# Score, value and gating matmuls placed on halves of the matrix array, without zero-padding

## The diff under test

Keys and values are stored once, without zeros. `scores` computes both key/value heads of a block and head group together: the head of `ty` 0 lies on partitions 0 to 63 and that of `ty` 1 on 64 to 127, so that successive matmuls contract over 64 rows each, on alternate row halves, into two PSUM banks. `pv` computes all of a block's value matmuls, alternating between outputs on partitions 0 to 63 and 64 to 127, and then the gating matmuls with 64 columns of weights each, likewise; it runs one block late. The bias of the gating becomes one operation, as do the copies of keys and of values out of PSUM. The scheduler's estimate of each new group carries 0.15 us more than its streaming.

```diff
 NCV = 78
 HEAD_PERM = [0, 4, 1, 5, 2, 6, 3, 7]
 MASKV = -1.0e30
-NFRONT = 6
 FILLS = 2
-SKEW = 2
+GROUPS = ((0,), (1,))
 NWS = 4
 NMS = 2
 
...
         FW = sb("FW", [128, NWS, 2048], BF16)
         MW = sb("MW", [128, NMS, 2048], BF16)
         QT = sb("QT", [128, 4, HT], BF16)
-        KP = sb("KP", [128, 2, HT + 128], BF16)
-        VP = sb("VP", [128, 10, 2, 128], BF16)
+        KP = sb("KP", [128, HT + 128], BF16)
+        VP = sb("VP", [128, 10, 128], BF16)
         GUT = sb("GUT", [128, 2, HT], BF16)
         GVN = sb("GVN", [128, 9, 256], BF16)
         PTt = sb("PTt", [128, 1, 16 + MXT], F32)
...
                 P.add("pool", [I("dma_start", out=masks[:], in_=masks_d)], 1.0, wr=[rmk], sem=P.new_dma_sem(), nbytes=131072, after=after)
                 P.add("dve", [I("tensor_scalar", out=nsink[:], in0=cvec[:, 62:78], scalar1=-1.0, scalar2=None, op0=ALU.mult)],
                       0.2, rd=[rcv], wr=[rcb])
-                P.add("dve", [I("memset", KP[64:128, 0, :], 0.0), I("memset", KP[0:64, 1, :], 0.0),
-                              I("memset", VP[:, :, 0, 64:128], 0.0), I("memset", VP[:, :, 1, 0:64], 0.0)], 3.0, wr=[rcb])
 
         def cv(col, n=1):
             return cvec[:, col:col + n]
...
             def k_tile(w, a0, a1):
                 g, N = zmm(w, 0, a0, a0 * 128, a1)
                 x0, x1 = (a0 - base) * 128, (a1 - base) * 128
-                P.add("act", [lambda e, hh=hh: e.activation(out=KP[hh * 64:(hh + 1) * 64, hh, x0:x1],
-                                                            in_=gb(g)[hh * 64:(hh + 1) * 64, 0:N], func=AF.Copy) for hh in range(2)],
-                      2 * t_act(N), rd=[g, rcb], wr=rs(rKP, *range(a0 - base, a1 - base)))
+                P.add("act", [lambda e: e.activation(out=KP[:, x0:x1], in_=gb(g)[:, 0:N], func=AF.Copy)],
+                      t_act(N), rd=[g], wr=rs(rKP, *range(a0 - base, a1 - base)))
 
             def v_block(w, b):
                 g = pG.new()
                 P.add("pe", [mm(lambda: gb(g)[:, 0:128], lambda k=k: H[:, k, b * 128:(b + 1) * 128],
                                 lambda k=k: MW[:, w.i, 1024 + k * 128:1024 + (k + 1) * 128], k == 0, k == 7) for k in range(8)],
                       t_mm(*[128] * 8), rd=[w] + hr(b, b + 1), wr=[g])
-                P.add("dve", [lambda e, hh=hh: e.tensor_copy(out=VP[:, b - base, hh, hh * 64:(hh + 1) * 64],
-                                                             in_=gb(g)[:, hh * 64:(hh + 1) * 64]) for hh in range(2)],
-                      2 * t_dve(64), rd=[g, rcb], wr=rs(rVP, b - base))
+                P.add("dve", [lambda e: e.tensor_copy(out=VP[:, b - base, :], in_=gb(g)[:, 0:128])],
+                      t_dve(128), rd=[g], wr=rs(rVP, b - base))
 
             def q_tile(w, o, c, a0, a1):
                 g, N = zmm(w, o, a0, a0 * 128, a1)
...
                                                      func=AF.Copy, scale=cv(56 + l * 2 + c))],
                       t_act(no, 1), rd=[g, rc], wr=[r for b in range(o0, a1) for r in yr(b, 6 + c, 7 + c)])
 
-            def unit(b, ty, gi, pt):
+            def scores(b, gis):
                 q0, q1 = (b - ob0) * 128, (b - ob0 + 1) * 128
                 k0, k1 = (b - base - 1) * 128, (b - base + 1) * 128
-                s, E, pm, sm = pG.new(), pE.new(), pPm.new(), psm.new()
+                ss = {(gi, ty): pG.new() for gi in gis for ty in range(2)}
+                rq = rs(rQ, *[(2 * gi + i, b - base) for gi in gis for i in range(2)])
+                P.add("pe", [mm(lambda gi=gi, ty=ty, i=i: gb(ss[gi, ty])[:, i * 256:(i + 1) * 256],
+                                lambda gi=gi, ty=ty, i=i: QT[ty * 64:(ty + 1) * 64, 2 * gi + i, q0:q1],
+                                lambda ty=ty: KP[ty * 64:(ty + 1) * 64, k0:k1], True, True)
+                             for gi in gis for i in range(2) for ty in range(2)],
+                      0.15 + t_mm(*[256] * (2 * len(gis))), rd=rq + rs(rKP, b - base - 1, b - base), wr=list(ss.values()))
+                return ss
+
+            def unit(b, ty, gi, pt, s):
+                E, pm, sm = pE.new(), pPm.new(), psm.new()
 
                 def half(kb):
                     return gb(s).rearrange("p (i k) -> p i k", i=2)[:, :, kb * 128:(kb + 1) * 128]
...
                     return masks[:, a0:a0 + 128].unsqueeze(1).broadcast_to([128, 2, 128])
 
                 sc = l * 8 + gi * 4 + ty * 2
-                P.add("pe", [mm(lambda i=i: gb(s)[:, i * 256:(i + 1) * 256], lambda i=i: QT[:, 2 * gi + i, q0:q1],
-                                lambda: KP[:, ty, k0:k1], True, True) for i in range(2)],
-                      t_mm(256, 256), rd=rs(rQ, (2 * gi, b - base), (2 * gi + 1, b - base)) + rs(rKP, b - base - 1, b - base), wr=[s])
                 P.add("dve", [lambda e: e.copy_predicated(out=half(1), mask=wide(0).bitcast(mybir.dt.uint16), data=half(0))],
                       t_dve(256), rd=[rmk], wr=[s])
                 if b == OWNB:
...
                 P.add("pool", [lambda e, kb=kb: e.tensor_tensor(out=PTs[:, pt.i, 2 * kb:2 * kb + 2, :], in0=PTs[:, pt.i, 2:4, :], in1=wide(256 + kb * 128), op=ALU.mult)
                                for kb in range(2)], 2 * t_pool(256), rd=[rmk], wr=[pt], lag=2.5)
 
-            def pv(b, gi, pts, o):
-                P.add("pe", [mm(lambda: gb(o)[:, gi * 256:(gi + 1) * 256], lambda ty=ty, kb=kb: VP[:, b - base - 1 + kb, ty, :],
-                                lambda ty=ty, kb=kb: PTs[:, pts[ty].i, 2 * kb:2 * kb + 2, :].rearrange("p i q -> p (i q)"),
-                                ty == 0 and kb == 0, ty == 1 and kb == 1) for ty in range(2) for kb in range(2)],
-                      t_mm(*[256] * 4), rd=pts + rs(rVP, b - base - 1, b - base), wr=[o], lag=0.5)
-                if gi == 1:
-                    P.add("act", [lambda e: e.activation(out=H[:, 0:4, b * 128:(b + 1) * 128],
-                                                         in_=gb(o).rearrange("p (c q) -> p c q", c=4), func=AF.Copy)],
-                          t_act(512), rd=[o], wr=yr(b, 0, 4))
-                    gmlp(b)
-
-            def gmlp(b):
+            def pv(b, pts):
                 q0, q1 = (b - ob0) * 128, (b - ob0 + 1) * 128
-                g, tg = pG.new(), ptg.new()
-                P.add("pe", [mm(lambda h=h: gb(g)[:, h * 128:(h + 1) * 128], lambda h=h: GVN[:, b - ob0, (h // 2) * 128:(h // 2 + 1) * 128],
-                                lambda h=h: WT[:, h * 128:(h + 1) * 128], True, True) for h in range(4)],
-                      t_mm(*[128] * 4), rd=rs(rGV, b - ob0) + [rWT], wr=[g])
-
-                def bias(hh):
-                    P.add("dve", [lambda e: e.tensor_tensor(
-                        out=tgb[hh * 64:(hh + 1) * 64, tg.i, :].rearrange("p (c q) -> p c q", c=2),
-                        in0=gb(g)[hh * 64:(hh + 1) * 64, :].rearrange("p (c h q) -> p c h q", c=2, h=2)[:, :, hh, :],
-                        in1=biasB[hh * 64:(hh + 1) * 64, :].rearrange("p (c q) -> p c q", c=2), op=ALU.add)],
-                          t_dve(256), rd=[g, rbias], wr=[tg])
-
-                bias(0)
-                bias(1)
+                o, g, tg = pG.new(), pG.new(), ptg.new()
+                ins = [mm(lambda gi=gi, ty=ty: gb(o)[ty * 64:(ty + 1) * 64, gi * 256:(gi + 1) * 256],
+                          lambda ty=ty, kb=kb: VP[:, b - base - 1 + kb, ty * 64:(ty + 1) * 64],
+                          lambda gi=gi, ty=ty, kb=kb: PTs[:, pts[gi, ty].i, 2 * kb:2 * kb + 2, :].rearrange("p i q -> p (i q)"),
+                          kb == 0, kb == 1) for gi in range(2) for kb in range(2) for ty in range(2)]
+                ins += [mm(lambda h=h: gb(g)[(h % 2) * 64:(h % 2 + 1) * 64, (h // 2) * 128:(h // 2 + 1) * 128],
+                           lambda h=h: GVN[:, b - ob0, h * 64:(h + 1) * 64],
+                           lambda h=h: WT[:, h * 128:(h + 1) * 128], True, True) for h in range(4)]
+                P.add("pe", ins, 0.15 + t_mm(256, 256, 256, 256, 128, 128),
+                      rd=list(pts.values()) + rs(rVP, b - base - 1, b - base) + rs(rGV, b - ob0) + [rWT], wr=[o, g], lag=0.5)
+                P.add("act", [lambda e: e.activation(out=H[:, 0:4, b * 128:(b + 1) * 128],
+                                                     in_=gb(o).rearrange("p (c q) -> p c q", c=4), func=AF.Copy)],
+                      t_act(512), rd=[o], wr=yr(b, 0, 4))
+                P.add("dve", [lambda e: e.tensor_tensor(out=tgb[:, tg.i, :], in0=gb(g)[:, 0:256], in1=biasB[:], op=ALU.add)],
+                      t_dve(256), rd=[g, rbias], wr=[tg])
                 P.add("pool", [lambda e: e.tensor_tensor(out=H[:, 4:6, b * 128:(b + 1) * 128], in0=tgb[:, tg.i, :].rearrange("p (c q) -> p c q", c=2),
                                                          in1=GUT[:, 0:2, q0:q1], op=ALU.mult)],
                       t_pool(256), rd=[tg] + rs(rGU, (0, b - base), (1, b - base)), wr=yr(b, 4, 6))
...
             norm_half(zb0, zb1, l * 24 + 8)
             if not first:
```

(36 more changed lines are left out.)

## What the kernel has to compute

```python
def sliding_window_attention(q, k, v, sinks):      # 8 query heads, 2 key/value heads, head dim 64
    ...
    scores = jnp.einsum('bnqgrd,bnkgd->bngrqk', qb, kb).astype(jnp.float32) * ATTN_SCALE
    ...                                            # band of 128, block 128 against 256 keys
    m = jnp.maximum(jnp.max(scores, axis=-1, keepdims=True), sink)
    p = jnp.exp(scores - m)
    p = p / (jnp.sum(p, axis=-1, keepdims=True) + jnp.exp(sink - m))
    o = jnp.einsum('bngrqk,bnkgd->bnqgrd', p.astype(v.dtype), vb)
    return o.reshape(b, s, ATTN_WIDTH)

def chunked_spatial_gating(u, v, v_norm, w_s, bias):   # 4 heads of 64, chunk 128
    ...
    f = jnp.einsum('hij,bcjhd->bcihd', w, vc) + bias.T[None, None, :, :, None]
    return u * f.reshape(b, s, GMLP_WIDTH)
```

## The kernel as it stood

| | |
|---|---|
| time, median of 3 runs | 2390.56 us (2390.24 to 2392.16) |
| profiled execution, span of its slowest core | 2389.9 us |
| spans of the 8 cores | 2377.9 to 2389.9 us |
| TensorE matmul busy | 2330.7 us, 98% of the span, 13592 matmuls |
| VectorE busy | 1395.2 us, 58% |
| ScalarE busy | 771.3 us, 32% |
| GpSimd busy | 762.5 us, 32% |
| chain that ended last: share of TensorE | 90% |
| granted TensorE clock of that core | 0.996 |

### One profiled run, no edit

The page is one execution under the profiler, slowest core; times in us unless marked ns, Lnnn a source line. Parts: engine busy times, 40 slices in busy tenths (PEclk is TensorE's granted clock), DMA queues, the critical chain, the costliest instruction groups (busy, mean ns, idle before and its releaser), DMA issues.

```text
span 2389.9 us, 43159 instructions; the slowest of 8 cores (2377.9 to 2389.9 us)
## 1 busy us (share of the span) xinstructions
PE 2330.7 (98%) x13592; PEld 1307.3 (55%) x13592; DVE 1395.2 (58%) x2817; ACT 771.3 (32%) x1743; POOL 762.5 (32%) x1062
## 2 busy tenths in 40 slices
PE   6999999999999999999999999999999999999997
PEld 3566666655555445566665666554454644544444
DVE  5633366867556785733346333758867478576335
ACT  4311255323255333411123111453333633242113
POOL 1300124653224563300022001336633256432111
PEclk9999999999999999999999999999999999999999
DMA  8544434444435444444434344445444444347443
GB/s 213 98 69 69 67 64 75 70 65 80 67 65 86 78 77 78 73 73 65 71 60 72 63 67 67 72 83 84 76 79 75 78 82 77 64 76 150 78 78 93
DMA packets 111581, 189.76 MB, mean 79 GB/s; under 512 B 44288, under 2 KB 78208, under 8 KB 110720
## 3 DMA queue, kind: packets, MB, share of 16 engines
q0 software_dynamic: 66640, 159.93, 42.2%
q1 hardware_dynamic: 44720, 27.08, 4.3%
HBM read 329.83 MB, written 8.39 MB: 142 GB/s over the span
## 4 chain that ended last, share of the span: by engine, by line
PE 90%; DVE 3%; issue 2%; DMA 2%; POOL 2%; ACT 1%; DVEq 0%; POOLq 0%; ACTq 0%; SPq 0%
PE PS L469 90%; DMA s_PTs<-s_Pm 1%; DMA s_FW<-wgu 1%; POOL s_accb L550 1%; POOL s_PTs L850 0%; DMA s_X<-xT 0%; DVE s_smb L835 0%; DVE s_dT L790 0%; DVE s_smb L843 0%; DVE s_X L624 0%; ACT s_sqb L527 0%; ACT s_Eb L839 0%; DVE s_X L570 0%; DVE PS L828 0%; DVE s_stm L608 0%
## 5 line engine op out<-in xcount | busy, mean ns | idle before, releaser
L469 PE MATMUL PS<-s_H,s_FW 128*128 128x384 bf16 (+1 forms) x7040 | 1329.5, 348 | 7.3 <-DMA s_FW<-wgu 5.1
L469 PEld LDWEIGHTS PS<-s_H,s_FW 128*128 128x128 bf16 x7040 | 688.0, 98 | 594.0 <-issue 14.3
L469 PE MATMUL PS<-s_aT,s_FW 128*128 128x384 bf16 (+3 forms) x3600 | 668.8, 344 | 4.8 <-DVE s_X L624 2.5
L611 DVE TENSOR_TENSOR s_aT<-s_stm,PS 128x384 bf16<-128x384 f32 (+1 forms) x440 | 266.3, 606 | 494.4 <-PE PS L469 476.8
L469 PEld LDWEIGHTS PS<-s_aT,s_FW 128*128 128x128 bf16 x3600 | 349.0, 98 | 293.0 <-issue 12.5
L624 DVE SCALAR_TENSOR_TENSOR s_X<-PS,s_X 128x384 f32<-128x384 f32 (+3 forms) x656 | 388.0, 597 | 185.4 <-PE PS L469 183.3
L603 ACT ACTIVATE s_stm<-PS 128x384 f32<-128x384 f32 (+1 forms) x242 | 123.4, 510 | 698.5 <-PE PS L469 693.8
L640 POOL DMA_DIRECT2D s_FW<-wdn x128 | 93.6, 731 | 542.1 <-PE PS L469 539.8
L469 PE MATMUL PS<-s_H,s_MW 128*128 128x384 bf16 (+2 forms) x1632 | 254.4, 313 | 0.0
L632 POOL DMA_DIRECT2D s_FW<-wgu x176 | 98.8, 561 | 478.8 <-PE PS L469 457.2
L527 ACT ACTIVATE s_sqb<-s_X 128x768 bf16<-128x768 f32 (+2 forms) x172 | 132.4, 789 | 248.9 <-DVE s_X L624 118.5
(11 more groups left out here) (76 smaller groups left out, 1221.4 us busy)
## 6 DMA issues: line engine op xcount, KB each, us to landing
s_FW<-wgu POOLq DMA_DIRECT2D x176, 512.0 KB, 5.8
s_FW<-wdn POOLq DMA_DIRECT2D x64, 384.0 KB, 5.0
s_FW<-wdn POOLq DMA_DIRECT2D x64, 320.0 KB, 4.5
s_MW<-win POOLq DMA_DIRECT2D x24, 512.0 KB, 6.1
s_MW<-wout POOLq DMA_DIRECT2D x16, 512.0 KB, 6.2
s_X<-xT SPq DMA_DIRECT2D x5, 1536.0 KB, 19.1
out<-s_X SPq DMA_DIRECT2D x6, 768.0 KB, 3.9
out<-s_X SPq DMA_DIRECT2D x6, 512.0 KB, 4.7
```

Of the source, the lines that this page charges most:

```text
L469: return lambda e: e.matmul(out(), lhsT=lhsT(), rhs=rhs(), start=start, stop=stop)
L611: P.add("dve", [lambda e: e.tensor_tensor(out=aT[:, j, l0:l1], in0=stm[:, s.i, 0:NT], in1=fb(u)[:, 0:NT], op=ALU.mult)], t_dve(NT), rd=[s, ...
```

## Measured

Change in run time: -0.47%.

The changed kernel takes 2378.3 us (2377.54 and 2379.13) where the kernel before takes 2390.4 us: ratio 0.9953, 95% interval 0.9935 to 0.9972, faster by half a per cent. The profiled execution took 2377.54 us itself; its cores spanned 2367.8 to 2376.0 us, against 2377.9 to 2389.9 us before.

A forecast was written before the change was run, and what follows sets the result against it. TensorE, busy 293.36 of the 300 us of a mixer stretch, was taken as the bound. Saving 32.4 us of streams less 16.2 for emptying leaves 16.2: 2390.6 - 16.2 + 3 of waits = about 2377 us, range 2362 to 2396.

The forecast's parts named there:

- Two halves pass at once, and 32.4 us of streams go: Score, value and gating matmuls on TensorE: 64.8 us of streams; two on different array halves at once save 32.4 us.
- The array empties once for each group, 0.164 us, 16.2 us in all: Change of array shape on TensorE: 99 score and value-and-gating groups each cost 0.164 us, 16.2 us together.
- The strongest objection: Array empties entering and leaving each group, 32.5 us; two-bank groups double 14 us of waits; about 2404 us; slower 0.19.
- All of this time lies on the path: TensorE in the mixer: all 64.8 us of score, value and gating streams count toward the kernel's time.
- Groups that take two banks at once add 3 us of waits: New groups take two of four PSUM banks at once, where TensorE already waits 8.8 and 5.2 us; estimated 3 us more.
- The smaller work of VectorE, ScalarE and GpSimd buys nothing directly: These three engines lose small operations, claimed to give no direct gain in time.

## Review

### Why the prediction was right, and what it mis-sized

The forecast was 2377 us with a range of 2362 to 2396 us; the kernel takes 2378.3 us. The main cause is that matmuls on two halves of the array run at the same time. With the same instructions in the same order, all on one half, the kernel took 2400.8 us; with halves replaced by full matmuls 2386.8 us; with both halves in use 2378.3 us. About 8.4 of the 12 us are the halves, and 3.5 to 5 us come from the rebuilt order of the work. Two terms of the sum were off, each by some 6 us or more, and they nearly cancelled: that the forecast came within 1.3 us is partly luck.

- *Two halves pass at once, and 32.4 us of streams go.* Right. Four score matmuls follow one another at two streams' length, and eight value matmuls take 0.46 us where eight full ones take 0.87.
- *The array empties once for each group, 0.164 us, 16.2 us in all.* Right in sum, not in kind. There is a gap on the way in, 0.098 us, and another on the way out, 0.095 us. The strongest objection had said that both ways are paid, and they are, but at 0.193 us together and not 0.33. There are 81 such stretches and not 99, since 11 pairs of score groups stand side by side and seven score groups directly behind a value and gating group, with one gap of 0.1 us between: 81 times 0.193 and 7 times 0.1 are 16.3 us. That changing the shape has this price was shown by one more change there and back in each of the 66 score groups, which added 0.242 us to each, the inserted matmul of 64 columns included. The Trainium skill's page TensorEngine Tiling (Array Packing), section Key Properties, says that a change of tiling mode drains TensorE; the trace agrees, with 0.098 and 0.095 us.
- *All of this time lies on the path.* This step failed in size. Between full and half matmuls in the same order TensorE's groups became 14.9 us shorter, and only 8.4 us reached the time. Over six cores with complete records the pauses of TensorE above 0.15 us were 45.3 us on average with full matmuls, 48.4 us with halves and 41.7 us with all on one half. So some 3 us went into longer waits, if one profiled execution of each, with cores that differ by 5 to 7 us, may be trusted that far; that the quicker array then waits for VectorE, ScalarE and the transposes fits the waits seen but was not tested. A further 2.3 us lie between the median and the slowest core: the median core gained 10.7 us (2381.6 to 2370.9), the slowest 8.4. About 1 us stays unexplained. A part was lost as well wherever array time was added: of 16.0 us 9.4 reached the slowest core and 12.3 the median core, of 32.2 us 22.5 and 25.4.
- *Groups that take two banks at once add 3 us of waits.* No such loss showed: the pauses of TensorE were 48.9 us on average before and 48.4 after, and the new order as a whole saved time. With all matmuls at full size it took 2386.8 us, and 2385.8 us (ratio to before 0.9978, 0.9968 to 0.9988) with the copies of keys and values and the bias doubled again as before, against 2390.2 and 2390.9 us for the old order. On the median core the order is worth only 0.6 to 2.1 us; the rest is that the slowest core stands nearer to the others. The 8.8 us for which TensorE had waited for the exponentials do not appear in it. Which part of the order does this, the value groups one block late, the paired banks or the other places of the fill-in work, stays open.
- *The smaller work of VectorE, ScalarE and GpSimd buys nothing directly.* Right as far as it was tried: giving the copies and the bias back to VectorE and ScalarE did not make the kernel slower (2385.8 us with them, 2386.8 without). Those of GpSimd were not given back.

### What to carry to other kernels

Two half-array matmuls at once halve the streaming, but each stretch of them pays 0.193 us for changing the shape and back: four 256-column matmuls save almost nothing (0.423 for 0.439 us), eight save 0.24 us, and a group of eight with four of 128 columns behind them 0.33 us (0.768 for 1.099), so collect them before changing shape. Pay attention to which half a matmul uses, and less to strict alternation. When a program rebuilds its order from estimated durations, separate the new order from the new operation by running the old operation in the new order; here it was 3.5 to 5 of 12 us. And look at the median core beside the slowest: on it the new order was worth 0.6 to 2.1 us and the halves 10.7.

### What was not expected of the hardware

Matmuls need not alternate between halves in the program: with four for one half and then four for the other, the second start came 14 ns after the first, and the kernel took 2377.2 us against 2378.3. With all eight value matmuls on one half no 256-column start came less than 108 ns after the one before it, so the matmul that started at 14 ns must be the first of the second four, ahead of three that stand before it in the program. How far ahead TensorE reaches was not tried beyond four.

The price of a change of shape is the same to row halves (the scores) and to column halves (values and gating) within 0.005 us: 0.098 and 0.096 us in front, 0.095 and 0.099 behind. The weights of the column halves load more slowly, half the columns in 109 ns, against 98 ns for the full 128 before; those of the row halves take 94 ns (durations are minimum, median and maximum):

```profile
L469 PEld LDWEIGHTS PS<-s_PTs,s_VP x264: 95/98/98, 414.8 to 2050.3; 128*128 128x128 bf16 x132
L468 PEld LDWEIGHTS PS<-s_PTs,s_VP x264: 106/109/111, 425.9 to 2036.2; 128*64 128x64 bf16 x132
L468 PEld LDWEIGHTS PS<-s_KP,s_QT x264: 92/94/96, 350.9 to 2013.3; 64*128 64x128 bf16 x132
```

Only the first pair of a group is slower: in a value group its successor started 133 ns after it, in a score group 120 ns, where later ones came after 109 ns. That the slower weight load is the reason for the 133 was not tested.
